# Twelve convolution taps go from GpSimd to VectorE, and ScalarE rounds weights one unit further ahead in the first branch

**Profile.** One profiled execution on the slowest core, in us unless ns is written; L12 is line 12 of the kernel. 1 busy time (PEld: TensorE's weight loads), 2 busy tenths in 40 slices (PEclk: granted clock), 3 DMA queues, 4 the chain that ended last, 5 costly groups with the idle time before them and its releaser, 6 DMA issues. The chain is left out here.

```text
span 3480.4 us, 40962 instructions
## 1 busy us (share of the span) xinstructions
PE 3316.3 (95%) x17376; PEld 2659.2 (76%) x17376; DVE 1334.9 (38%) x1942; ACT 1204.7 (35%) x1816; POOL 1327.5 (38%) x555
## 2 busy tenths in 40 slices
PE   8889999999899999999999879999999999999998
PEld 6678788887687788867677757888678778778886
DVE  8953421214434411232358453001374261133633
ACT  4443422224444322234334223222244432242332
POOL 4744244443253344433252013444334324414443
PEclk9999999999999999999999989999999999999999
DMA  4232122232132222223122022223222212202231
GB/s 154 79 103 86 54 97 97 97 97 92 54 115 79 73 97 97 96 86 105 49 93 98 3 85 85 97 97 96 90 98 96 79 49 97 96 26 97 97 121 67
DMA packets 83005, 302.48 MB, mean 87 GB/s; under 512 B 9060, under 2 KB 10888, under 8 KB 81928
## 3 DMA queue, kind: packets, MB, share of 16 engines
q1 hardware_dynamic: 78368, 280.55, 24.3%
q10 hardware_dynamic: 4456, 19.33, 1.5%
HBM read 290.39 MB, written 9.44 MB: 86 GB/s over the span
## 5 line engine op out<-in xcount | busy, mean ns | idle before, releaser
L3085 POOL TENSOR_TENSOR WL<-RW,WH 128x1024 fp32r<-128x1024 f32 x527 | 1291.8, 2453 | 2125.4 <-ACT WH L269 2124.9
L274 PE MATMUL PS<-XH,WH 128*128 128x512 f32 x2968 | 1169.1, 394 | 51.0 <-DVE XL L932 16.5
L275 PE MATMUL PS<-XL,WH 128*128 128x512 f32 x2968 | 1160.1, 391 | 0.0
L276 PE MATMUL PS<-XH,WL 128*128 128x512 f32 x2968 | 1159.6, 391 | 0.0
L269 ACT ACTIVATE WH<-RW 128x1024 fp32r<-128x1024 f32 x527 | 553.6, 1053 | 819.2 <-PE PS L276 719.1
L274 PEld LDWEIGHTS PS<-XH,WH 128*128 128x128 f32 x2968 | 560.3, 189 | 187.8 <-POOL WL L3085 35.1
L276 PEld LDWEIGHTS PS<-XH,WL 128*128 128x128 f32 x2968 | 560.1, 189 | 117.7
L275 PEld LDWEIGHTS PS<-XL,WH 128*128 128x128 f32 x2968 | 560.5, 189 | 116.7 <-issue 2.2
L274 PE MATMUL PS<-YH,WH 128*128 128x512 f32 (+1 forms) x928 | 350.9, 378 | 15.2 <-DVE YL L877 7.3
L275 PE MATMUL PS<-YL,WH 128*128 128x512 f32 (+1 forms) x928 | 349.4, 377 | 0.0
L276 PE MATMUL PS<-YH,WL 128*128 128x512 f32 (+1 forms) x928 | 349.4, 376 | 0.0
(11 more groups left out here) (523 smaller groups left out, 3187.0 us busy)
## 6 DMA issues: line engine op xcount, KB each, us to landing
RW<-in_units SPq DMA_DIRECT2D x527, 512.0 KB, 3.3
spill<-X ACTq DMA_DIRECT2D x2, 2048.0 KB, 7.1
X<-in_xT SPq DMA_DIRECT2D x8, 256.0 KB, 5.7
A<-spill ACTq DMA_DIRECT2D x1, 2048.0 KB, 8.2
X<-spill ACTq DMA_DIRECT2D x4, 512.0 KB, 6.2
X<-spill ACTq DMA_DIRECT2D x1, 2048.0 KB, 8.4
out_T<-X ACTq DMA_DIRECT2D x4, 512.0 KB, 3.0
spill<-X ACTq DMA_DIRECT2D x1, 1536.0 KB, 5.1
```

What stands on the lines that cost most here:

```text
L274: mm(out, hi, xh, start=first, stop=False)
L275: mm(out, hi, xl, start=False, stop=False)
L276: return mm(out, lo, xh, start=False, stop=last)
L3085: nc.gpsimd.tensor_tensor(WL[:, u % SPLIT, :], RW[:, u % RAW, :], WH[:, u % SPLIT, :].bitcast(F32), ALU.subtract).then_inc(split_done, 1)
```

**Old kernel.**

- time, median of 3 runs: 3478.89 us (3477.01 to 3481.8)
- the profiled execution's own time: 3482.17 us
- its span: 3480.4 us
- mean granted TensorE clock: 0.982
- TensorE busy (matmuls): 3316.3 us, 95%
- VectorE busy: 1334.9 us, 38%
- ScalarE busy: 1204.7 us, 35%
- GpSimd busy: 1327.5 us, 38%

**Computes.**

```python
def _causal_depthwise_conv(x, w, b):
    """x (B, S, C), w (CONV_WIDTH, C), b (C,): y_t = sum_k w_k x_{t-CONV_WIDTH+1+k} + b."""   # CONV_WIDTH = 31
    ...

def _mixer_hgrn2_conv(h, w_in, w_out, lb, out_norm, dw_w, dw_b, ln_g, ln_b):
    proj = h @ w_in
    qz, fz, iz, gz, glu_a, glu_b = jnp.split(proj, [...], axis=-1)
    f = lb + (1.0 - lb) * jax.nn.sigmoid(fz)
    o = _hgrn2_chunkwise(jax.nn.silu(qz), f, iz)       # uses log(f), its running sum, and exponentials of it
    ...
    c = glu_a * jax.nn.sigmoid(glu_b)
    c = _causal_depthwise_conv(c, dw_w, dw_b)          # 512 channels, 31 taps
    o_b = jax.nn.silu(_layernorm(c, ln_g, ln_b))
    return jnp.concatenate([o_a, o_b], axis=-1) @ w_out
```

**Patch.** GpSimd's twelve taps and their semaphore go; VectorE makes all 124 taps, with new numbers of taps between its other operations. In the glu, q and f units (f without its last) and in g, ScalarE rounds unit u + 4 instead of u + 3 ahead of unit u's function.

```diff
-POOL_TAPS = 12
...
                         if self.func is not ACT.Copy:
                             if j < self.n - 1 or self.then is None:
-                                w_hi(act, st, u + SPLIT)
+                                w_hi(act, st, u + SPLIT + (j in self.ahead))
                             st.wait_ge(*reached(f"ev{e}"))
...
                         if self.of:
-                            w_hi(act, st, u + SPLIT)
+                            w_hi(act, st, u + SPLIT + self.eager)
                         st.wait_ge(*reached(f"gated{e}"))
...
-        def pool_tap(pool, sh):
-            y, w = T(7), vec("conv_dw_w", 3 * 31 + 30 - sh)
...
-                nc.gpsimd.tensor_scalar(T(6)[:, sh:], T(3)[:, :S - sh], w, None, ALU.mult).then_inc(pool_taps, 1)
-                pool.wait_ge(pool_taps, 2 * sh - 2)
-                nc.gpsimd.tensor_tensor(y[:, sh:], y[:, sh:], T(6)[:, sh:], ALU.add).then_inc(pool_taps, 1)
...
-                if sum(taps_done) == 4 * 31 - POOL_TAPS:
+                if sum(taps_done) == 4 * 31:
                     return
...
-            conv(st, 4)
-        glu = Pairs("l0.glu", 4, at(0), ACT.Sigmoid, of=1, ready="n0", late=n0, between=glu_dve, between_act=glu_act)
+            conv(st, (4, 4, 5, 4)[i])
+        Pairs("l0.glu", 4, at(0), ACT.Sigmoid, of=1, ready="n0", late=n0, between=glu_dve, between_act=glu_act, eager=1)
...
-        Linear("l0.q", dst=at(8), func=ACT.Silu, late=n0, between=q_dve, between_act=q_act, between_pe=q_pe)
+        Linear("l0.q", dst=at(8), func=ACT.Silu, late=n0, between=q_dve, between_act=q_act, between_pe=q_pe, ahead=range(4))
...
-        Linear("l0.f", dst=at(12), func=ACT.Sigmoid, late=n0, between=lambda st, j: conv(st, 5 if j < 3 else 0), between_act=f_act)
+        Linear("l0.f", dst=at(12), func=ACT.Sigmoid, late=n0, between=lambda st, j: conv(st, 6 if j < 3 else 0), between_act=f_act, ahead=range(3))
...
-            conv(st, 3)
+            conv(st, 6)
         vs(h_gates)
...
-            conv(st, 3)
+            conv(st, 5)
         vs(h_cum)
...
-            conv(st, (5, 3, 2, 4)[j])
-        Linear("l0.g", dst=at(20), func=ACT.Silu, late=n0, between=g_dve, between_act=g_act)
+            conv(st, (6, 3, 2, 5)[j])
+        Linear("l0.g", dst=at(20), func=ACT.Silu, late=n0, between=g_dve, between_act=g_act, ahead=range(4))
...
-                if U0["l0.q"] + 3 <= u < U0["l0.q"] + 3 + POOL_TAPS:
-                    pool_tap(pool, u - U0["l0.q"] - 2)
```

More of the change, by code:

```diff
@@ L214, in program @@
         loads = [sem(f"load{i}") for i in range(28)]
-        pool_taps = sem("pool_taps")
         scalar_steps, vector_steps, tensor_steps = sem("scalar_steps"), sem("vector_steps"), sem("tensor_steps")
@@ L323, in __init__ @@
                          scale=1.0, alpha=None, pre=(), squares=None, total=False, u_off=0, late=None, first=1, summing=KT + 1,
-                         between=None, rstd_at=1, opening=False, opened=None, between_act=None, between_pe=None, begun=0):
-                self.begun = begun
+                         between=None, rstd_at=1, opening=False, opened=None, between_act=None, between_pe=None, begun=0, ahead=()):
+                self.begun, self.ahead = begun, ahead
                 self.name, self.dst, self.func, self.cols = name, dst, func, cols
@@ L440, in __init__ @@
             def __init__(self, name, n, dst, func, of=0, yh=None, acc=False, ready=None, u_off=0, func2=None, late=None, first=1,
-                         between=None, between_act=None, between_pe=None):
+                         between=None, between_act=None, between_pe=None, eager=0):
+                self.eager = eager
                 self.between, self.between_act, self.between_pe = between, between_act, between_pe
@@ L1353, in program @@
         taps_done = [0] * 4
-        def pool_tap(pool, sh):
-            y, w = T(7), vec("conv_dw_w", 3 * 31 + 30 - sh)
[L1357 to L1362, removed]
-                nc.gpsimd.tensor_scalar(T(6)[:, sh:], T(3)[:, :S - sh], w, None, ALU.mult).then_inc(pool_taps, 1)
-                pool.wait_ge(pool_taps, 2 * sh - 2)
-                nc.gpsimd.tensor_tensor(y[:, sh:], y[:, sh:], T(6)[:, sh:], ALU.add).then_inc(pool_taps, 1)
         def conv(st, n):
             for _ in range(n):
-                if sum(taps_done) == 4 * 31 - POOL_TAPS:
+                if sum(taps_done) == 4 * 31:
                     return
                 k = sum(taps_done) // 31
-                sh = taps_done[k] if k < 3 or taps_done[k] == 0 else taps_done[k] + POOL_TAPS
+                sh = taps_done[k]
                 w, y = vec("conv_dw_w", k * 31 + 30 - sh), bank(4 + k)
                 st.settle()
[L1376 to L1379, removed]
+                if sh == 0:
                     st.do(v.tensor_scalar(y, T(k), w, None, ALU.mult))
@@ L1383, in conv @@
                           f"conv.sum{k}")
-                taps_done[k] += 1
+                taps_done[k] = sh + 1
         def conv_out(st, k):
             st.wait(f"conv.sum{k}")
-            if k == 2:
-                st.wait_ge(pool_taps, 2 * POOL_TAPS - 1)
             st.do(a_.activation(T(4 + k), bank(4 + k), ACT.Identity, bias=vec("conv_dw_b", k)), f"conv.out{k}")
```

**After the run.** Run time stayed within half a per cent, down by 0.14%.

| | before | after |
|---|---|---|
| time, median of 17 runs each | 3477.42 us (3475.46 to 3481.8) | 3472.76 us (3470.36 to 3475.17) |
| ratio of the times | | 0.9986, 95% interval 0.9979 to 0.9992 |
| span of the profiled execution | 3480.4 us | 3471.9 us |
| mean granted TensorE clock | 0.982 | 0.984 |

The kernel became 4.7 us faster. The two profiled executions differ by more, 8.5 us. At the end of the stage that the change touches, the first masked copy of the attention (`COPY_PREDICATED`) stands at 199.64 us before and at 194.41 us after. 5.2 us of it are made by then, 0.3 us of them ahead of the glu units (the first row factor is taken at 28.20 us before and at 27.88 us after). The rest of the span's difference is in the main scatter: the profiled execution before took 3482.17 us, 4.8 us above its kernel's median, and the one after 3473.67 us, 0.9 us above.

What follows compares the result with a forecast made beforehand. VectorE, nearly always busy from 57 to 195 us, was taken to bound the stage, TensorE waiting on late-rounded weights. Taps +1.5 us, late key units +4 us, less 2 us for a product: net about +2 us, 3481 us, range 3472 to 3489.

Steps and rivals of the forecast that it cites:

- twelve more taps on VectorE: First mixer's projections: 9.3 us more VectorE work, of which idle time in the key projection takes in 7.8 us: +1.5 us.
- late key units: Key projection: the last four units start only behind g's late functions, ending at 197 us for 193, +4 us.
- one product: The 2048-wide product on VectorE took 4.50 us, others about 2.3; if GpSimd's load slowed it, 2 us come back.
- the one that sized the earlier rounding: q and f units: rounding one unit further ahead takes ScalarE's waits off TensorE's path, about 1 us near 100 us.
- a stall of TensorE of about 1 us: Near 100 us, from ScalarE's waits in the q and f units; earlier rounding was to remove it.
- The taps' price: On VectorE, a tap takes 4.66/6 = 0.78 us, so twelve more are 9.3 us of work.
- The nine taps ahead of g: Nine of the twelve added taps fall ahead of g's first eviction on VectorE, which comes 7 us later.
- The logarithm: ScalarE, after the gates: the unit after f is still rounded behind it, 3.1 us later; TensorE only waits longer.
- strongest way to faster: VectorE, freed of GpSimd, keeps up; TensorE's two large stalls and lowered clock vanish; about 12 us come back, 3467 us.
- both large stalls of TensorE: TensorE busy only 2.09 us of the six from 126 us and 1.28 us of the six from 162 us.

**Why the prediction missed.**

The prediction said: net about +2 us, 3481 us, because of twelve more taps on VectorE and late key units (4 us later at their end), less 2 us for one product. The time came out 4.7 us below the kernel before, 3472.76 us for 3477.42 us. That is just inside the range of 3472 to 3489 us and within the band of 0.2% that had a chance of 0.69, but clear of no change and on the other side of it.

The main cause of the outcome is that ScalarE's earlier rounding in the glu units moved GpSimd's subtractions away from operations of VectorE that read two inputs from SBUF. VectorE, nearly always busy in this stage and holding the evictions on which the functions and the later rounding wait, got through them sooner. With the earlier rounding in the glu units alone, the kernel of before took 3473.63 us, 3.9 us less; the changed kernel without it took 3479.15 us, 6.4 us more. The operations concerned are the low halves of the cross attention's memory, four pairs of 128x256 operations between the glu units. They took 11.2 us before (2.61, 2.64, 2.67, 3.27) and 7.0 us after. That it is the neighbour, and not the order of the rounding, was shown by one more subtraction of GpSimd's beside each pair, whose result nobody reads: the pairs went to 3.8 to 4.0 us, the sums behind them from 0.95 to 3.0 us, and the kernel took 3490.06 us.

A second, smaller cause is TensorE's. With g's units rounded ahead, key unit 25 is rounded behind g's first function and not its second, at 157.65 us for 164.87 us, and TensorE's wait for it fell from 5.5 to 2.1 us. VectorE was 2.4 us earlier than before at the first key eviction and 6.0 us earlier at the last.

- The failed step is the one that sized the earlier rounding. It spoke of ScalarE's waits in the q and f units and of a stall of TensorE of about 1 us, and gave the glu units and g nothing, without a reason. Alone, the earlier rounding took 7.0 us off (3470.58 us): 3.9 us from the glu units by way of VectorE, and 3 us more from q, f and g.
- VectorE's durations were taken over as constants, but for one product of 4.50 us from which 2 us might come back. That one was rightly suspected (2.29 us after). The four scans fell from 8.90 to 6.72 us, the four gate passes from 3.81 to 1.92 us, and the low halves by 4.2 us. By g's first eviction these save 4.2 + 2.2 + 1.9 + 0.3 (the difference behind the scans) + 2.2 = 10.8 us, and nine more taps cost 9 x 0.77 = 6.9 us; the stage also began 0.3 us sooner. The eviction came 4.1 us earlier, at 155.05 us for 159.16, where the prediction had it 7 us later.
- The end of the key units was put at 197 us, 4 us later, because they start behind g's late functions. They do, but the functions came earlier and key unit 25 one function sooner: the last eviction stood at 186.98 us, before at 192.98 us.
- The taps' price was right: a tap takes 0.78 us on VectorE with or without GpSimd beside it. So was the direction, for the move alone made no gain: 3479.16 us, 1.6 us above the kernel before, and the interval of the ratio (0.9997 to 1.0015) includes no change. That this is near the forecast of +2 us is partly luck. The nine taps ahead of g, which were to cost 7 us at g's first eviction, were paid for in full by the scans, the gate passes and the products, short now that GpSimd is quiet beside them (g's first eviction at 159.06 us, before 159.16 us). With GpSimd's old work put back for nobody, the changed kernel took 3476.42 us, 3.7 us more.
- The logarithm was right: it still holds up the next unit, and TensorE, there earlier, still waits 5.6 us for it (5.3 us before). But this unit came 3.3 us earlier, at 123.05 us for 126.36, where the prediction put it 3.1 us later.
- In its strongest way to faster, the prediction had VectorE freed of GpSimd beside it. It tied this to both large stalls of TensorE going away, at 3467 us. The stall behind the logarithm stayed, and the one near 162 us shrank.

The Trainium skill, in SBUF — State Buffer, section Who interferes with whom, says that a VectorE instruction with two SBUF inputs contends with a GpSimd instruction that reads SBUF, and that one with at most one SBUF input, outside the two-port modes, doesn't. The traces agree: the two-input low halves ended 0.67 to 0.68 us after GpSimd's subtraction in three cases, while six taps, with one input in PSUM, took 4.66 us with GpSimd busy beside them and 4.67 us with it idle. Of VectorE in a two-port mode it also says that whoever issues first holds the shared ports for the whole instruction, and the other blocks fully. The scans read two tensors, and in them both engines are slower in turn (6.72 to 8.90 us on VectorE, and GpSimd's 128x501 multiplication beside them 2.45 us for 1.55), which is what instructions that alternate would look like. The gate passes have one tensor input and took 3.81 us beside GpSimd for 1.92 us; whether they ran in a two-port mode, as the rule would then ask, no trace shows.

How the 3 us of the q, f and g units come about is read from traces, and no run takes it apart. In the kernel of before with all units rounded ahead, against the one with the glu units alone ahead, the gate passes took 1.92 us for 3.79, because GpSimd had just gone idle, and one product in g took 3.16 us for 2.28, beside a subtraction. TensorE's wait near 162 us fell from 5.5 to 2.0 us and gave 2.9 us more by the last key eviction. That is 3.9 us at the end of the key units; the medians differ by 3.05 us. With the taps moved and the glu units not ahead, the same edit gave nothing, 3479.15 us against 3479.16 us: TensorE gained there too, but the fourth pair of low halves had grown from 2.84 to 4.99 us. Not settled is how much g's units alone are worth.

**What to carry to other kernels.**

When two engines share a way into memory, a recorded duration is no constant of the operation: before moving work, look for equal shapes with different times (4.50 us and 2.29 us), and add start and duration to see whether the long one ends with a neighbour's instruction. Here an edit of one argument that shifted GpSimd by a few microseconds was worth more than moving twelve taps off it, and the taps' move took back about 2 us of what all the earlier rounding gave. A change made of two parts is worth timing as two: the better kernel was the earlier rounding alone, by the medians (3470.58 us against 3472.76 us; their intervals against the kernel before overlap).

**What the runs showed of the hardware.**

- A two-input VectorE instruction of 128x256 elements took 0.47 us at its shortest and 2.44 us at its longest, by what GpSimd did beside it. The wait is inside its recorded time; no idle time is shown ahead of it.
- A pair of such instructions beside three subtractions in a row took 4.99 us, beside two in a row 2.60 to 3.27 us, and beside one 1.65 to 1.90 us in the changed kernel.
- The gate passes, with one tensor input and two per-partition scalars from SBUF, took 1.92 us with GpSimd idle and 3.81 us with it at work beside them.
- In the changed kernel TensorE's mean granted clock was 0.57 of its upper level (2.4 GHz) from 126 to 132 us, near the lower one (1.2 GHz), behind a wait of 5.6 us in which it did nothing, and 1.00 again from 132 us.
